# Moving weight loads and modulation products in the opening stages of a transformer layer

**Profile.** One profiled execution on the slowest core, in us unless ns is written; L12 is line 12 of the kernel. 1 busy time (PEld: TensorE's weight loads), 2 busy tenths in 40 slices (PEclk: granted clock), 3 DMA queues, 4 the chain that ended last, 5 costly groups with the idle time before them and its releaser, 6 DMA issues.

```text
span 1682.5 us, 26420 instructions; the slowest of 8 cores (1673.6 to 1682.5 us)
## 1 busy us (share of the span) xinstructions
PE 1574.8 (94%) x9286; PEld 786.7 (47%) x9286; DVE 677.8 (40%) x1060; ACT 604.4 (36%) x1116; POOL 433.9 (26%) x256
## 2 busy tenths in 40 slices
PE   0389897999999999999999999999999999999997
PEld 0245343446666666445444444444444444444443
DVE  0277446664232222466233333333333333333326
ACT  1164036768888787035211111111111111111134
POOL 1001134552101010040404431434143413342231
PEclk9999998999999999999999999999999999999999
DMA  9999998776947689647723663366435643565414
GB/s 159 186 301 206 162 160 147 133 129 97 182 95 123 116 151 141 175 59 87 106 44 58 100 99 58 49 97 100 66 52 85 101 74 53 76 101 78 80 55 163
DMA packets 92734, 189.40 MB, mean 113 GB/s; under 512 B 4157, under 2 KB 65341, under 8 KB 88896
## 3 DMA queue, kind: packets, MB, share of 16 engines
q0 software_dynamic: 78112, 142.65, 56.6%
q1 hardware_dynamic: 14496, 45.06, 8.1%
HBM read 321.95 MB, written 8.39 MB: 196 GB/s over the span
## 4 chain that ended last, share of the span: by engine, by line
PE 85%; DMA 9%; DVE 1%; issue 1%; ACT 1%; POOL 1%; DVEq 0%; ACTq 0%; POOLq 0%; SPq 0%
PE psum L744 26%; PE psum L725 25%; PE psum L701 7%; PE psum L476 6%; DMA arena<-w_ada 6%; PE psum L571 6%; PE psum L586 5%; PE psum L414 3%; DMA arena<-w_in 2%; PE psum L432 2%; PE psum L362 1%; POOL arena L1355 1%; DMA arena<-w 1%; PE psum L621 1%; ACT arena L863 1%
## 5 line engine op out<-in xcount | busy, mean ns | idle before, releaser
L1229 DVE TENSOR_TENSOR arena<-psum,arena 128x512 f32<-128x512 f32 x480 | 309.3, 686 | 552.4 <-PE psum L744 552.1
L744 PE MATMUL psum<-arena 128*128 128x512 bf16 x2048 | 453.2, 380 | 2.7 <-POOL arena L1355 2.7
L725 PE MATMUL psum<-arena 128*128 128x512 bf16 x2048 | 451.7, 379 | 0.0
L1355 POOL TENSOR_TENSOR arena<-arena 128x2048 bf16<-128x2048 bf16 x64 | 261.4, 4109 | 239.5 <-DMA arena<-w 239.5
L744 PEld LDWEIGHTS psum<-arena 128*128 128x128 bf16 x2048 | 200.9, 98 | 245.6 <-issue 5.3
L904 ACT ACTIVATE arena<-psum 128x512 f32<-128x512 f32 x128 | 75.4, 589 | 663.8 <-PE psum L725 663.8
L725 PEld LDWEIGHTS psum<-arena 128*128 128x128 bf16 x2048 | 200.1, 98 | 241.3
L863 ACT ACTIVATE arena<-psum 128x768 bf16<-128x768 f32 x288 | 227.1, 810 | 46.0 <-PE psum L571 36.1
L476 PE MATMUL psum<-arena 128*128 128x512 bf16 x672 | 156.2, 386 | 5.3 <-DMA arena<-w_in 5.0
L586 PE MATMUL psum<-arena 128*128 128x129 bf16 x1728 | 144.8, 220 | 0.3 <-ACT arena L863 0.3
L571 PE MATMUL psum<-arena 128*128 128x384 bf16 x576 | 140.9, 326 | 3.3 <-ACT arena L863 1.0
(11 more groups left out here) (131 smaller groups left out, 989.5 us busy)
## 6 DMA issues: line engine op xcount, KB each, us to landing
arena<-w_ada POOLq DMA_DIRECT2D x48, 1024.0 KB, 18.2
arena<-w POOLq DMA_DIRECT2D x24, 2048.0 KB, 30.8
arena<-x_own SPq DMA_DIRECT2D x16, 1024.0 KB, 11.5
arena<-w_in POOLq DMA_DIRECT2D x6, 2048.0 KB, 21.2
arena<-w POOLq DMA_DIRECT2D x8, 1536.0 KB, 13.9
arena<-x_oth SPq DMA_DIRECT2D x8, 1024.0 KB, 10.1
arena<-w_out POOLq DMA_DIRECT2D x4, 2048.0 KB, 23.8
out<-arena SPq DMA_DIRECT2D x14, 512.0 KB, 2.6
```

The lines of the kernel that those rows point to most:

```text
L725: ins = e.matmul(PS(a_item(b, j, tg) % 4), lhsT=WB[b % 2][:, kc, j * 128:(j + 1) * 128], rhs=h2T[:, kc, tg * 512:(tg + 1) * 512], start=kc ...
L744: ins = e.matmul(PS(b0 + ci), lhsT=A2T[b % 2][:, j, t * 128:(t + 1) * 128], rhs=W2C[b % 2][j][:, cb * 512:(cb + 1) * 512], start=n == 0, s ...
L1229: e.tensor_tensor(out=ACC[t][:, ca], in0=PS(b0 + ci), in1=ACC[t][:, ca], op=ALU.add).then_inc(d_bacc, 1)
L1355: e.tensor_tensor(out=W2C[b % 2][j], in0=W2C[b % 2][j], in1=GT2, op=ALU.mult).then_inc(g_w2, 1)
```

**Timings so far.**

| | before |
|---|---|
| time, median of 3 runs | 1682.43 us (1682.29 to 1682.75) |
| profiled execution, its own time | 1684.06 us |
| its span on the slowest core | 1682.5 us |
| cores' spans | 1673.6 to 1682.5 us |
| PE busy | 1574.8 us, 94% |
| DMA share and rate, 150 to 190 us | 1.04 at 159 GB/s |
| PE busy in 190 to 230 us, in 270 to 310 us | 33.65 and 29.88 of 40 us |
| granted clock in 198 to 202 us, in 278 to 282 us | 0.50 and 0.50 |

**Computes.**

```python
def hybrid_layer(x, ctx, mod_lat, mod_ctx, ...):
    sh1, sc1, gt1, sh2, sc2, gt2 = jnp.split(mod_lat, 6, axis=-1)   # silu(c) @ w_ada + b_ada
    csh1, csc1, ... = jnp.split(mod_ctx, 6, axis=-1)
    hc = rmsnorm(ctx, g1) * (1 + csc1) + csh1          # 256 context tokens
    kc, vc = split(hc @ w_in[:, 1536:2560])
    h = rmsnorm(x, g1) * (1 + sc1) + sh1               # 2,048 latent tokens
    q, k, v, u = split_proj(h @ w_in)                  # 12 Q heads, 4 K/V heads, 4 Fourier groups
    q, k = rope(rmsnorm(q)), rope(rmsnorm(k))          # kc: rmsnorm alone
    x = x + gt1 * (concat[attention(q, [kc, k], [vc, v]), fourier_mix(u)] @ w_out)
    h2 = rmsnorm(x, g2) * (1 + sc2) + sh2
    return rmsnorm(x + gt2 * (relu(h2 @ w1) ** 2 @ w2))
```

**Change tried.** Value weights are waited for ahead of the third token tile's load, and TensorE runs V0 and V1 before it flips tiles 2 and 3. The ticks of the first shift stand behind V14 to V17 (before: V16 and V17) and behind u1, u3 and u5 (before: u1, u3, u5 and u7). K weights are issued behind the fourth tick pair, as before, which now is V17's. Five K units stay open instead of six; the last shift ticks, the column selection and the first shift row stand between them. The second scale's ticks start behind the sixth K unit instead of ahead of the key row. PSUM banks, the places of key flips and the points at which pieces are issued follow.

```diff
--- before.py
+++ after.py
@@ -303,19 +303,20 @@
         a_fs, a_fin, g_fin, d_fin = sem('a_fs'), sem('a_fin'), sem('g_fin'), sem('d_fin')
 
         PLAN, N6, N7 = attention_plan()
-        SHIFT_TICKS = (16, 17)
-        U_TICKS = (1, 3, 5, 7)
-        NOPEN = 6
+        SHIFT_TICKS = (14, 15, 16, 17)
+        U_TICKS = (1, 3, 5)
+        NOPEN = 5
         WU_XN = (6, 9, 12, 14)
         FP = ((0, 2), (1, 3), (4, 6), (5, 7))
         UF_DONE = (2, 3, 5, 6)
         ACT_KC = (1, 3, 5, 7, 9, 11)
         DVE_KC = (0, 2, 4, 6, 8, 10, 12, 13, 14, 15)
         DVE_SHIFTS = {6: 2, 7: 2, 8: 2, 9: 2, 10: 1, 11: 1}
-        MID_FLIPS = {9: (2,), 10: (3,), 13: (7,), 17: (12,), 18: (13,), 19: (15,)}
-        LATE_FLIPS = {6: (), 7: (0,), 8: (1,), 9: (), 10: (4,), 11: (5,), 12: (6,), 13: (8,), 14: (9,), 15: (10,), 16: (11,), 17: (), 18: (14,), 19: (16,), 20: (17,)}
-        PIECES_AT = {0: (3, 4, 5), 6: (6,), 9: (7,)}
-        QK_BANKS = [2, 3, 0, 1, 4, 5] + [(2, 3, 0, 1, 4)[i % 5] for i in range(20)] + [u % 4 for u in range(26, NQK)]
+        MID_FLIPS = {6: (0,), 9: (4,), 10: (5,), 11: (6,)}
+        LATE_FLIPS = {5: (), 6: (1,), 7: (2,), 8: (3,), 9: (), 10: (), 11: (7,), 20: (16,), 21: (17, 18)}
+        K_TICKS = (2, 2) + (1,) * 10 + (2, 0, 1, 0, 1)
+        PIECES_AT = {1: (3,), 2: (4,), 5: (5,), 7: (6,), 10: (7,)}
+        QK_BANKS = [(2, 3, 0, 1, 4)[u % 5] for u in range(30)] + [u % 4 for u in range(30, NQK)]
 
         def ada1_need(m, p):
             return 16 * ((0 if m == 1 else (3, 3, 2)[p % 3]) + p // 3 + 1)
@@ -330,7 +331,7 @@
             return 2 - 2 * (k % 2)
 
         def bank_flip(v):
-            return 7 if v < 3 else 7 - 2 * (v % 2) if v < 23 else 4 + v % 2
+            return 7 - 2 * (v % 2) if v < 28 else 4 + v % 2
 
         def a_item(b, j, tg):
             return 8 * b + (4 * tg + j if b == 0 else 2 * j + tg)
@@ -342,13 +343,13 @@
             return ((3,), (), (4,), (5,), (6, 7), (8, 9))[t] if t < 6 else (t + 4,) if t + 4 < NT else ()
 
         def flip_ahead(t):
-            return ((2,), (), (3,), (4,), (5,), (6, 7))[t] if t < 6 else (t + 2,) if t + 2 < NT else ()
+            return ((), (), (2, 3), (4,), (5,), (6, 7))[t] if t < 6 else (t + 2,) if t + 2 < NT else ()
 
         def flips_behind(u):
-            return LATE_FLIPS[u] if u < 21 else (u - 3,)
+            return LATE_FLIPS[u] if u in LATE_FLIPS else (u - 4,) if u < 20 else (u - 3,)
 
         def k_ticks(u):
-            return 1 if 7 <= u < 18 or u == 20 else 0
+            return K_TICKS[u - NOPEN] if NOPEN <= u < NOPEN + 17 else 0
 
         def bank_taken(u):
             return max(v for v in range(u) if QK_BANKS[v] == QK_BANKS[u])
@@ -433,7 +434,7 @@
             ins.then_inc(p_u, 1)
 
         def pe_fourier_input(e):
-            kc = 4
+            kc = 8
             for c, pair in enumerate(FP):
                 for a, i in enumerate(pair):
                     n = 2 * c + a
@@ -446,11 +447,9 @@
         def pe_qk_flip(e, u, bank):
             if u == 0:
                 e.wait_ge(d_krow, 5)
-            elif u < 3:
-                e.wait_ge(a_qev, u)
-            elif u in (3, 24):
-                e.wait_ge(a_ra, (6, 26)[u // 24])
-            elif u < NQK - 3:
+            elif u == 28:
+                e.wait_ge(a_ra, 30)
+            elif 2 <= u < NQK - 3:
                 e.wait_ge(a_qev, u - 1)
             if u in (16, 17):
                 e.wait_ge(d_qctx, u - 15)
@@ -505,20 +504,15 @@
                     e.wait_ge(d_pq, 9)
                 pe_qk_half(e, u, u, 0, 0, False)
                 pe_qk_half(e, u, u, 0, 1, False)
-                if u == 2:
-                    pe_ada1(e, 0, 12)
-                    pe_ada1(e, 0, 13)
-                if u == 4:
+                if u == 1:
                     pe_ada1(e, 0, 14)
                     pe_ada1(e, 0, 15)
-            e.wait_ge(d_mrow, 2)
-            pe_select(e, 7, MODROW1).then_inc(p_sel, 1)
-            for tick in range(4):
-                pe_adk(e, tick)
-            e.wait_ge(d_shb, 4)
-            pe_shift_row(e, 0)
-            pe_adk(e, 4)
-            pe_adk(e, 5)
+                if u == 2:
+                    e.wait_ge(d_mrow, 2)
+                    pe_select(e, 7, MODROW1).then_inc(p_sel, 1)
+                if u == 3:
+                    e.wait_ge(d_shb, 4)
+                    pe_shift_row(e, 0)
             e.wait_ge(d_krow, 2)
             for u in range(NOPEN):
                 pe_k_row(e, u, u)
@@ -526,7 +520,7 @@
 
         def pe_qk(e):
             pe_k_first(e)
-            tick = 6
+            tick = 0
             for u, (t, cb) in enumerate(QKU):
                 if u < NOPEN:
                     continue
@@ -1002,7 +996,11 @@
             dve_flip_x(e, 0, 4)
             dve_flip_x(e, 1, 2)
             dve_norm_x(e, 2)
-            for t in range(NT):
+            dve_flip_x(e, 2, 4)
+            dve_norm_x(e, 3)
+            dve_flip_x(e, 3, 4)
+            dve_norm_x(e, 4)
+            for t in range(3, NT):
                 for n in flip_ahead(t):
                     dve_flip_x(e, n, 4)
                 for n in norm_ahead(t):
@@ -1304,7 +1302,7 @@
                 for p in PIECES_AT.get(u, ()):
                     e.wait_ge(p_adk, p - 2)
                     pool_ada(e, 4, p, ADAK[p % 3], l_adk[p % 3])
-                if u == 1:
+                if u == 3:
                     e.wait_ge(p_shk, 2)
                     pool_w(e, 1, w_in[:, 0:512])
                 pool_gains(e, u + 2)
@@ -1405,9 +1403,8 @@
             sp_x(e, 0)
             e.wait_ge(l_ada[1], ada1_need(1, 4))
             sp_x(e, 1)
-            e.wait_ge(l_ada[1], ada1_need(1, 7))
+            e.wait_ge(l_wb[0], 16)
             sp_x(e, 2)
-            e.wait_ge(l_wb[0], 16)
             sp_x(e, 3)
             e.dma_start(out=qkg, in_=qkg_d[:, :, :]).then_inc(l_qkg, 16)
             for t in range(4, NT):
```

**Outcome.** Change in run time: +0.66%.

| | before | after |
|---|---|---|
| time, median of 4 runs each | 1682.36 us | 1693.22 us |
| ratio | | 1.0066, 95% interval 1.0052 to 1.0079 |
| profiled execution, its own time | 1684.06 us | 1692.81 us |
| its span on the slowest core | 1682.5 us (core 7) | 1690.8 us (core 6) |
| cores' spans | 1673.6 to 1682.5 us | 1682.9 to 1690.8 us |

The kernel is slower by 10.9 us.

What follows compares the result with a forecast made beforehand. In the first 310 us TensorE was taken to alternate between matmuls and waits for weights by DMA. Removed 20 us plus 1, given back about 15 to 16: some 5 us faster, 1677.5 us, between 1671 and 1685.5.

Steps and rivals of the forecast that it cites:

- the third token tile: Token stage: dropping this tile behind the value weights only reorders transfers; 1 us gained.
- which waits go, and that the opening stages set the end: First 310 us: 5.0 us for K weights and 11.7 us for w_ada pieces at stake; gains there carry to the end.
- the K weights were to go out 8 to 12 us earlier: Before the first K unit: with four pieces used behind V14 to V17, K weights are issued some 8 to 12 us earlier.
- ticks that run ahead of a full DMA queue: New waits: about 4 us behind V14 to V17, 6 to 8 us behind U5, with 2 us of low clock.
- a larger gain elsewhere: First 310 us: three waits and the half clock behind them, some 20 us lost, counted as removed, plus 1.
- another 1 to 2 us goes to key flips that follow their units more closely: Key flips: following their units more closely gives back 1 to 2 us.
- The prediction's own terms of what is given back: Waits behind V14 to V17 and U5, low clock and key flips, put at about 15 to 16 us together.
- The rival that the prediction named: Full DMA queue makes every earlier tick a half-clock wait; 20 us return and 6 more, 1688 us; chance of slower 0.18.
- The half clock was counted only behind u5: Among the new waits, 2 us of low clock was forecast, with the 6 to 8 us wait behind U5.

**Why the prediction was wrong.**

It forecast about 5 us less, 1677.5; the kernel takes 10.9 us more, 1693.2. The change has three parts, and kernels that undo or keep them singly share the loss out: ticks of the first shift (modulation products that stand between V tiles and Fourier units) moved ahead, 7.2 to 7.5 us; order of the third token tile, about 2.7 us; K stage, 1.2 us, within its noise. Together 11.1 to 11.4 us. The main cause of the loss is the moved ticks, and the reason that nothing stands against it is a circle of waits through GpSimd's queue that eats up the K stage's gain.

**Right: which waits go, and that the opening stages set the end.** The wait of 5.0 us for K weights and that of 10.1 us for a piece (1 MB of w_ada) of the second scale are gone. From the first attention matmul to the end the slowest core takes 1682.5 - 389.6 = 1292.9 us before and 1690.8 - 400.4 = 1290.4 after, so the loss arises ahead of it. But the K weights were to go out 8 to 12 us earlier, and on the slowest cores they went out 3.7 us earlier, at 175.97 instead of 179.66 us, as their issue stands behind V17's tick. PE began its first K unit at 215.69 us instead of 199.12, so that the wait for them is gone in part because PE came later.

**Right in kind, too small: ticks that run ahead of a full DMA queue.** It forecast 4 us of waits behind V14 to V17 (the last value tiles), 6 to 8 behind u5 (the sixth Fourier unit) and 2 us of low clock, some 13 in all, for the 7 us that earlier K weights bring. On the slowest core the waits are 5.5 us and 5.6 us (up to 9.0 on others), and the half clock (1.2 GHz instead of 2.4) comes twice, 2.5 us behind V17 and 2.2 behind u5: 15.8 us. The piece wanted behind u5 was forecast for about 203 us and was waited for until 205.6. With the ticks put back where they were the kernel took 1684.4 us, 3.4 over before, and with tokens and ticks put back 1.0007 of before against 1.0050 with the tokens alone. The prediction had these waits as a term and booked them against a larger gain elsewhere.

**The step that failed: "another 1 to 2 us goes to key flips that follow their units more closely".** Key flips (the transposes of finished K units) waited 8.2 to 8.3 us for GpSimd on every core, with 2.7 us of half clock behind them on the slowest, and not for the reason given. GpSimd's queue is one line: a piece's issue waits for PE's tick that frees the buffer, and the additions that end a unit's rotation stand behind that issue. When the second scale's ticks moved from ahead of the key row to behind the sixth K unit and later, the queue stood still for 14.25 us before its first piece, the additions came late, PE's flips waited for them, and the next ticks, behind those flips in PE's own line, came late in turn. Before, the pieces of this stretch waited for nothing in the queue. With nothing changed but the places of the pieces' issues in GpSimd's queue the waits fell to at most 0.8 us. The Trainium skill's page "DMA: Bandwidth & Descriptors" (section "Anatomy of one DMA — SWDGE (gpsimd) path") says that a DMA's semaphore wait happens on the issuing sequencer before dispatch; the trace agrees, the 14.25 us are idle time of GpSimd's queue.

**Also missed: the idle DMA engines.** Pieces go out only behind ticks, so later ticks left the slowest core's DMA engines at shares of 0.19 from 230 to 240 us and 0.09 from 240 to 250, where they had been at 0.69 and 1.00, and what was not moved then was wanted later. It shows once the circle is open: with the pieces' places moved alone, PE waits 3.5 to 6.2 us for a piece issued behind 2 MB of Q weights, and the kernel takes 1688.5 us. With the Q weights behind that piece as well it takes 1.0015 of before, 8.6 us less than the change as it stands. The same two moves on the K stage's part alone give 0.9963 (0.9946 to 0.9980), 7.4 us less than without them: that is the price of the circle and of the order of the transfers together, found twice, and the K stage's part without it is a gain of 6 us.

**Wrong in sign, small: the third token tile.** It forecast 1 us gained; about 2.7 us were lost. The tile's load was moved behind the value weights, so that its norm and flip, done before while those weights were on their way, now stand in line ahead of the fourth tile's. V2, the value tile that needs it, starts at 94.9 us at the latest and at half clock (5.13 us instead of 3.62); with the old order back it starts at 92.5 at the latest.

**The sum.** The prediction's own terms of what is given back add up to 13 to 16 us, not 15 to 16. By the slowest core's rows the ticks cost about 3 us more than forecast, the key flips about 9 more, and the tokens lost 2.7 us where 1 was to be gained: nearly 16 us together, an estimate, which is the distance from 1677.5 to 1693.2. More than half of this distance from the forecast is the key flips; of the loss against before, most is the ticks. The rival that the prediction named, every earlier tick becoming a wait with half clock behind it, at 1688 us, has the moved ticks' part right; the flips are not in it.

**Half clock at more places than one.** The half clock was counted only behind u5. After waits of 0.97, 1.67 and 2.84 us with one V tile between them, the next tick and the units behind it ran at 1.2 GHz (a granted clock of 0.50 from 174 to 178 us), as they did after the single wait of 5.64 us (0.50 from 206 to 210). The Trainium skill's page "TensorE: Matmul & The Clock Gate" (section "HAM oscillation — how this bites in real kernels") says that waits for DMA between groups of matmuls can bring the lower clock back again and again; the trace agrees for the waits for pieces, with 2.5 and 2.2 us at two places; the 2.7 us stand behind waits for GpSimd's additions. Not every wait brings it: on the slowest core of the K stage's part alone with the later issues, the K unit behind a wait of 3.53 us for a piece took its usual 3.62 us.

Open: the split between tokens and ticks rests on intervals that overlap and, for the ticks alone, on one execution of the whole chip and the cores 0 to 3 of four. A kernel with the shift's ticks ahead but fewer of them was not tried, nor one with the Q weights moved alone, which would part the circle's price from that of the transfers' order.

**What to carry to other kernels.**

When a product that frees a buffer is moved, follow the buffer's next transfer too: which queue issues it, what stands behind that issue in the queue, and whether the product itself waits for any of that. In a stretch where the DMA engines are full, moving a consumer ahead of its transfer only moves a wait, and here such waits brought 2.2 to 2.5 us of half clock at two places; where they then stand idle, the bytes are missing later. Three small moves in one change are worth running apart: the best part of this one was a gain of 6 us, with the issue places mended, hidden under two losses.

**What the runs showed of the hardware.**

In the eight kernels' profiled executions the cores of a pair (0 and 1, 2 and 3, and so on) part in the token stage: they start V2 1.0 to 4.7 us apart, and in 31 of the 32 pairs the later one also took longer. In the profiled execution after, V2 starts at 94.4 to 94.9 us on cores 0, 2, 4 and 6 and at 90.0 to 91.2 on the others; before, at 89.0 to 89.4 and 91.4 to 92.3. Which of a pair is late changes from one execution to the next: in two executions of the changed kernel cores 0 and 1 took 1690.4 and 1686.3 us, then 1686.7 and 1690.5. An early core can give a wrong picture of what limits the kernel; the rows here come from late ones.
